# A second pair of split tensors, and a new order on ScalarE, in a two-block transformer kernel

### What does this kernel compute?

```python
def first_block(x, ...):
    h = x
    for l in range(DEPTH):
        h = h + hybrid_mixer(rms_norm(h, attn_norm[l]), positions, w_in[l], ...)
        h = h + hierarchical_moe(rms_norm(h, ffn_norm[l]), w_group[l], w_router[l], ...)
    return rms_norm(h, final_norm)

def second_block(x, ...):
    for l in range(DEPTH):
        u = x @ w_in[l]
        ...
        gates = jax.nn.sigmoid(g + b_gate[l]).reshape(B, S, N_BRANCHES, D)
        m = gates[:, :, 0] * y_a + gates[:, :, 1] * y_b + gates[:, :, 2] * y_c
        x = layer_norm(DEEPNORM_ALPHA * x + m @ w_o[l], ln1_g[l], ln1_b[l])
        h = jnp.square(jax.nn.relu(x @ w_ff1[l] + b_ff1[l]))
        x = layer_norm(DEEPNORM_ALPHA * x + h @ w_ff2[l] + b_ff2[l], ln2_g[l], ln2_b[l])
    return x
```

### Which lines change?

A pair `aside_hi`, `aside_lo` is laid over `r3` behind `mT`. The gated sums are split into it pair by pair, each after its own addition, and the first four feed-forward tiles are split into it while the first product runs. At the start ScalarE splits weights before it takes the turned input, does the sines two slabs later, and runs an activation early. At the end of the mixture ScalarE squares what VectorE has added.

```diff
+        with nc.sbuf_tensor("mT_place", [P, KD * SEQ], F32), \
+                nc.sbuf_tensor("aside_hi", [P, KD, SEQ], F32R) as aside_hi, \
+                nc.sbuf_tensor("aside_lo", [P, KD, SEQ], F32R) as aside_lo:
+
+            aside = tuple(y[(slice(None),) * 3] for y in (aside_hi, aside_lo))
...
 TensorE:
                 for _ in range(3):
-                    tokens()
-                tokens_by_tile()
+                    tokens(aside)
+                tokens_by_tile(aside)
...
+                    y = aside if i < 4 else xT
...
 ScalarE:
             def mixer1(l):
-                if l == 0:
-                    turned_hi(KD, lambda k: vec("attn_norm", KD * l + k))
-                    begin(8)
-                else:
-                    begin(8)
-                    turned_hi(KD, lambda k: vec("attn_norm", KD * l + k))
+                begin(8)
+                turned_hi(KD, lambda k: vec("attn_norm", KD * l + k))
+                slab_evac()
+                slab_evac(lambda: nc.scalar.copy(k_rope[0:MLA_QK, :], bank_a()[0:MLA_QK, 0:SEQ]).then_inc(a_free, 1))
                 if l == 0:
                     sines_and_lambda()
-                slab_evac()
-                slab_evac(lambda: nc.scalar.copy(k_rope[0:MLA_QK, :], bank_a()[0:MLA_QK, 0:SEQ]).then_inc(a_free, 1))
...
+                    for t in range(TT):
+                        for n in range(2):
+                            act.wait_ge(m["x_added"], r * (2 * TT) + 2 * t + n + 1)
+                            f(part(r2, 4896, BANK), x[:, t, n * BANK:(n + 1) * BANK], ACT.Square, scale=D ** -0.5,
+                              accum_out=sq_sums[:, t, n:n + 1])
+                            act.drain()
...
-                for _ in range(4):
+                for _ in range(3):
                     slab_evac()
-                act.wait_ge(mT_ready, l + 1)
                 for i in range(4):
-                    nc.scalar.copy(xT[0][:, 2 * i:2 * i + 2, :], mT[:, 2 * i:2 * i + 2, :]).then_inc(xT_hi, 1)
+                    if i == 2:
+                        slab_evac()
+                    act.wait_ge(mT_ready, 4 * l + i + 1)
+                    nc.scalar.copy(aside[0][:, 2 * i:2 * i + 2, :], mT[:, 2 * i:2 * i + 2, :]).then_inc(xT_hi, 1)
...
                     slab_evac(relu)
-                for i in range(3):
-                    hidden_hi(i)
+                    if 4 <= s < 12 and s % 2 == 0:
+                        hidden_hi(s // 2 - 2)
+
                 for i in range(16):
-                    if i + 3 < 16:
+                    if 4 <= i + 3 < 16:
                         hidden_hi(i + 3)
                     slab_evac()
...
             act.wait_ge(vecs_ready, 1)
+
+            f(lam[:, 0:1], vec("attn_norm", 0), ACT.Copy, scale=vec("attn_norm", 0)).then_inc(table_in, 1)
...
 VectorE:
+                            if branch == 2:
+
+                                ve.drain().then_inc(mT_ready, 1)
+                                if b:
+                                    split_lo(mT[:, 2 * b - 2:2 * b, :], 2 * b - 2, 2, aside)
...
-                ve.sem_inc(mT_ready, 1)
                 ve.sem_inc(gates_used, 1)
-                for i in range(4):
-                    split_lo(mT[:, 2 * i:2 * i + 2, :], 2 * i, 2)
+                split_lo(mT[:, 6:8, :], 6, 2, aside)
...
-                            ve.drain()
-                            squares(t, n, BANK, part(r2, 4896, BANK))
+                            ve.drain().then_inc(m["x_added"], 1)
                 ve.drain().then_inc(m["dve_done"], 1)
+                ve.wait_ge(m["act_done"], 1)
...
+                    if 5 <= s < 12 and s % 2:
+                        i = (s - 5) // 2
+                        split_lo(hT[:, 2 * i:2 * i + 2, :], 2 * i, 2, aside)
-                for i in range(16):
+                for i in range(4, 16):
                     split_lo(hT[:, 2 * i:2 * i + 2, :], 2 * (i % 4), 2)
```

More of the change, by code:

```diff
@@ L280, in build @@
         sq_parts = small[:, 16:24].rearrange("p (t i) -> p t i", t=TT)
+        sq_sums = small[:, 236:242].rearrange("p (t i) -> p t i", t=TT)
         rstd = small[:, 32:64]
@@ L346, in build @@
         x_final = sem("x_final")
-        vecs_ready = sem("vecs_ready")
+        vecs_ready, table_in = sem("vecs_ready"), sem("table_in")
         ff_read = sem("ff_read")
@@ L352, in build @@
                 "a_full", "a_free", "v_full", "v_free", "t_full", "t_free", "e_full", "e_free", "sg_ready", "exp_ready",
-                "gates_in", "hs_ready", "h_ready", "down_done", "y_free", "pe_done", "act_done", "dve_done", "turn_go")})
+                "gates_in", "hs_ready", "h_ready", "down_done", "y_free", "pe_done", "act_done", "dve_done", "turn_go",
+                "x_added")})
             moe[l]["full"] = [sem(f"moe{l}_full{i}") for i in range(SLOTS_E)]
@@ L552, in features, with tokens @@
                         done(half_read, nread.up())
-            def tokens():
+            def tokens(y=xT):
                 split_slab(KD, 256, False)
@@ L563, in tokens @@
                             last = mm3(bank[:, t * 256:(t + 1) * 256],
-                                       both(xT, ALL, i * KD // 2 + k, slice(t * P, (t + 1) * P)), both(w, ALL, k, ALL),
+                                       both(y, ALL, i * KD // 2 + k, slice(t * P, (t + 1) * P)), both(w, ALL, k, ALL),
                                        i == 0 and t == 0 and k == 0, i == 1 and k == KD // 2 - 1)
@@ L571, in tokens, with tokens_by_tile @@
                         done(half_read, nread.up())
-            def tokens_by_tile():
+            def tokens_by_tile(y):
                 split_slab(KD, 256, False)
@@ L579, in tokens_by_tile @@
                     for k in range(KD):
-                        last = mm3(bank[:, 0:256], both(xT, ALL, k, slice(t * P, (t + 1) * P)),
+                        last = mm3(bank[:, 0:256], both(y, ALL, k, slice(t * P, (t + 1) * P)),
                                    both(w[k // (KD // 2)], ALL, k % (KD // 2), ALL), k == 0, k == KD - 1)
@@ L1057, in mixer2 @@
                                 for n in range(2):
-                                    last = mm3(banks[2 * t + n], both(xT, ALL, 2 * (i % 4) + k, slice(t * P, (t + 1) * P)),
+                                    last = mm3(banks[2 * t + n], both(y, ALL, 2 * (i % 4) + k, slice(t * P, (t + 1) * P)),
                                                both(w[k], ALL, 0, slice(n * BANK, (n + 1) * BANK)), False, k == 1)
@@ L1345, in mixer2, with hidden_hi @@
                 turned_hi(KD, lambda k: None)
+                def hidden_hi(i):
+                    act.wait_ge(h_ready, 16 * l + i + 1)
+                    if i >= 8:
+                        act.wait_ge(ff_read, 15 * l + i - 3)
+                    nc.scalar.copy((aside if i < 4 else xT)[0][:, 2 * (i % 4):2 * (i % 4) + 2, :],
+                                   hT[:, 2 * i:2 * i + 2, :]).then_inc(xT_hi, 1)
                 for s in range(16):
@@ L1431, in squares, with rms_scale @@
                                         sq_parts[:, t, i:i + 1])
-            def rms_scale(parts):
+            def rms_scale(parts, sums=sq_parts):
                 ve.drain()
-                v_.tensor_reduce(ssq[:, 0:TT], sq_parts[:, :, 0:parts], AX.X, ALU.add)
+                v_.tensor_reduce(ssq[:, 0:TT], sums[:, :, 0:parts], AX.X, ALU.add)
                 ve.drain()
@@ L1462, in turned_lo, with split_lo @@
                     ve.sem_inc(v_free, 1)
-            def split_lo(src, k, n):
+            def split_lo(src, k, n, y=xT):
                 ve.wait_ge(xT_hi, n_hi.up())
-                v_.tensor_tensor(xT[1][:, k:k + n, :], src, xT[0][:, k:k + n, :].bitcast(F32),
+                v_.tensor_tensor(y[1][:, k:k + n, :], src, y[0][:, k:k + n, :].bitcast(F32),
                                  ALU.subtract).then_inc(xT_lo, 1)
@@ L1571, in angles_and_lambda @@
                 ve.sem_inc(angle_ready, 1)
+                ve.wait_ge(table_in, 1)
                 for l in range(DEPTH):
@@ L1587, in mixer1 @@
                     ve.drain().then_inc(vecs_ready, 1)
-                rms_scale(2 if l else 1)
+                if l:
+                    rms_scale(3, sq_sums)
+                else:
+                    rms_scale(1)
+                    v_.memset(sq_sums[:, :, 2], EPS1)
                 normed().then_inc(xs_ready, 1)
@@ L2045, in _ @@
                 mixture(l)
-            rms_scale(2)
+            rms_scale(3, sq_sums)
             ve.wait_ge(rows_in, 16)
```

### What did one profiled run look like?

How to read it: one execution, slowest core, us unless ns; L and a number is a source line. 1 busy time by engine, 2 the same in 40 slices (tenths; PEclk the granted TensorE clock), 3 DMA queues, 4 the chain that set the end, 5 groups by cost and what they waited for, 6 DMA issues and landing times.

```text
span 1840.4 us, 29072 instructions
## 1 busy us (share of the span) xinstructions
PE 1649.9 (90%) x11508; PEld 1372.2 (75%) x11508; DVE 748.2 (41%) x1531; ACT 679.2 (37%) x1173; POOL 795.2 (43%) x332
## 2 busy tenths in 40 slices
PE   5989899997988999869989888989799898889896
PEld 4868555447777555439988888988699888889885
DVE  4446211125446111135873344124448733441244
ACT  2443211112343111114365533544343655335442
POOL 2512000005212000018754466868588544668685
PEclk8988899998988999989999799999899988999998
DMA  7216799993218999975532244545455332445450
GB/s 243 91 69 264 293 420 420 421 421 141 92 37 330 368 421 421 420 324 184 167 122 102 92 145 185 186 153 191 137 172 172 115 115 92 143 188 185 153 190 23
DMA packets 55941, 386.86 MB, mean 210 GB/s; under 512 B 6272, under 2 KB 7680, under 8 KB 10496
## 3 DMA queue, kind: packets, MB, share of 16 engines
q1 hardware_dynamic: 55808, 385.01, 55.5%
HBM read 383.94 MB, written 1.05 MB: 209 GB/s over the span
## 4 chain that ended last, share of the span: by engine, by line
PE 77%; DVE 10%; ACT 5%; issue 3%; DVEq 2%; POOL 2%; DMA 1%; ACTq 1%; POOLq 0%; SPq 0%
PE ps_a L894 11%; PE ps_v L524 8%; PE ps_a L524 8%; PE ps_v L525 8%; PE ps_v L526 8%; PE ps_a L525 7%; PE ps_a L526 7%; PE ps_o L918 6%; PE ps_o L651 2%; POOL w_lo L2064 2%; PE ps_v L944 1%; ACT w_hi L1116 1%; ACT r L1155 1%; PE ps_v L623 1%; PE ps_v L872 1%
## 5 line engine op out<-in xcount | busy, mean ns | idle before, releaser
L2064 POOL TENSOR_TENSOR w_lo<-slabs,w_hi 128x1024 fp32r<-128x1024 f32 x328 | 795.0, 2432 | 1025.7 <-ACT w_hi L1116 730.6
L1116 ACT CAST w_hi<-slabs 128x1024 fp32r<-128x1024 f32 x328 | 340.5, 1045 | 382.5 <-PE ps_v L526 277.3
L524 PE MATMUL ps_a<-xT_hi,w_hi 128*128 128x256 f32 (+1 forms) x1360 | 394.7, 290 | 14.5 <-POOL w_lo L2064 13.8
L525 PE MATMUL ps_a<-xT_lo,w_hi 128*128 128x256 f32 (+1 forms) x1360 | 388.4, 286 | 0.0
L526 PE MATMUL ps_a<-xT_hi,w_lo 128*128 128x256 f32 (+1 forms) x1360 | 388.1, 285 | 0.0
L524 PE MATMUL ps_v<-w_hi,xT_hi 128*128 128x256 f32 (+2 forms) x768 | 252.9, 329 | 35.4 <-DVE xT_lo L1467 19.6
L524 PEld LDWEIGHTS ps_a<-xT_hi,w_hi 128*128 128x128 f32 (+1 forms) x1360 | 264.4, 194 | 21.4 <-POOL w_lo L2064 16.9
L525 PEld LDWEIGHTS ps_a<-xT_lo,w_hi 128*128 128x128 f32 (+1 forms) x1360 | 264.6, 195 | 1.5 <-issue 1.4
L526 PEld LDWEIGHTS ps_a<-xT_hi,w_lo 128*128 128x128 f32 (+1 forms) x1360 | 264.2, 194 | 0.0
L525 PE MATMUL ps_v<-w_lo,xT_hi 128*128 128x256 f32 (+2 forms) x768 | 250.7, 326 | 0.0
L526 PE MATMUL ps_v<-w_hi,xT_lo 128*128 128x256 f32 (+2 forms) x768 | 250.1, 326 | 0.0
(11 more groups left out here) (269 smaller groups left out, 2488.6 us busy)
## 6 DMA issues: line engine op xcount, KB each, us to landing
slabs<-in_weights SPq DMA_DIRECT2D x162, 1024.0 KB, 4.8
r<-in_w_gate SPq DMA_DIRECT2D x32, 1024.0 KB, 15.8
r<-in_w_up SPq DMA_DIRECT2D x32, 1024.0 KB, 16.4
slabs<-in_w_up SPq DMA_DIRECT2D x28, 1024.0 KB, 18.2
r<-in_w_down SPq DMA_DIRECT2D x28, 1024.0 KB, 18.0
slabs<-in_w_down SPq DMA_DIRECT2D x24, 1024.0 KB, 18.1
slabs<-in_w_gate SPq DMA_DIRECT2D x20, 1024.0 KB, 17.5
w_places<-in_w_gate SPq DMA_DIRECT2D x8, 1024.0 KB, 13.7
```

The costliest lines, as they stand in the source:

```text
L524: mm(o, w[0], y[0], start=start, stop=False, skip_group_check=True)
L525: mm(o, w[0], y[1], start=False, stop=False, skip_group_check=True)
L1116: nc.scalar.copy(w_hi[:, j % STAGES, 0:n].rearrange("p (k n) -> p k n", n=src.shape[2]), src).then_inc(hi_ready, 1)
L2064: nc.gpsimd.tensor_tensor(lo, src, hi.bitcast(F32), ALU.subtract).then_inc(lo_ready, 1)
```

### How long did it take before?

| | |
|---|---|
| median of 3 runs | 1839.58 us (1837.68 to 1843.77) |
| profiled execution | 1842.92 us, span 1840.4 us |
| TensorE busy (PE) | 1649.9 us, 90% |
| VectorE (DVE), ScalarE (ACT), GpSimd (POOL) busy | 748.2, 679.2, 795.2 us |
| mean granted TensorE clock | 0.94 |
| chain of waits, by engine | PE 77%, DVE 10%, ACT 5%, issue 3% |
| ScalarE's first table load | 1.28 us at 15.86 us, in the chain |
| first weight split by ScalarE | 0.94 us at 20.18 us, in the chain |
| second stop of TensorE at the start | 35.59 to 38.50 us |

### What was expected?

TensorE, busy 90% of the span, was the bound, so only its stops and the low clock after them could yield. 17 + 8 + 10 + 7 = 42 us, less 2 for new waits, gave 1800 us, range 1790 to 1813.

### What happened to the run time?

New time over old: 0.9837, so faster.

The changed kernel takes 1811.39 us (1810.83 to 1814.22, 4 runs) against 1841.67 us of the kernel before: ratio 0.9837, 95% interval 0.9808 to 0.9866, 30 us less. It lies in the range, and 11 us above the time that was predicted. The profiled execution has a span of 1812.3 us and a mean granted clock of 0.953. That span is 28.1 us shorter than before. TensorE ran the same 11508 matmuls: it stood still for 180.6 us (1812.3 less 1631.7) instead of 190.5, so 10 us of waiting went, and it was busy 18 us less. The busy time fell because fewer matmuls ran at the lower clock: the mean granted clock of the timed runs is 0.953 to 0.956, and 0.939 to 0.946 in those of the kernel before.

The account below looks back on a forecast made before the run.

Parts of the forecast that it names:

- The prediction had 17 us: Before the second feed-forward product: splitting the first four tiles beforehand removes TensorE's wait and slow matmuls, 2 x 8.4 = 17 us.
- The start, 10 us predicted: Kernel start: TensorE begins earlier, and its wait while ScalarE waits for the sines goes, with slow matmuls; together 10 us.
- its second stop: Start: TensorE stands 3 us while ScalarE waits for the sines, about 2.5 us of slow matmuls behind; both go.
- TensorE starts some 5 us earlier: Start: GpSimd's 2.36 us weight split, the 1.28 us table load and ScalarE's 0.94 us leave the chain, some 5 us.
- The ends of the mixtures, 7 us predicted: End of each mixture: squares move from VectorE to ScalarE, saving about 4.5 us, and 2.5 us in the second layer.
- With the squares on ScalarE beside the additions about 4.5 us go: Mixture's end: VectorE's additions and squares run from 411.48 to 420.50; squaring on ScalarE alongside saves about 4.5 us.
- where 2.5 us were expected: Second layer's mixture end: additions and squares hold back the load of the final gains; moving the squares saves 2.5 us.
- The sum of the branches, 8 us predicted: Sum of branches, split by pairs: half the wait and most slow matmuls go, 4 us a layer, 8 us.
- half of TensorE's wait was to go: Sum of branches: two pairs are ready, only the last pair's work follows the last matmul; half of about 4.4 us goes.
- The route named for a slower end: First feed-forward product: VectorE's and GpSimd's subtractions collide, costing TensorE 43 us; with ScalarE held up at branch sums, 1846 us; slower 0.02.

### Why was the prediction right in its direction and range, and 11 us short?

**Main cause.** The kernel got faster because TensorE no longer stops between the two feed-forward products. The kernel before with this part of the change alone, the early split of the first four hidden tiles into the second pair, took 1823.4 us, 21 us less (ratio 0.9887, interval 0.9857 to 0.9918); 16 us of it are counted in the trace of the two feed-forward stretches. The prediction had 17 us: 5.4 us of waiting and 3 us of slow matmuls in each of two layers. Right, and right for its reason: each of the two first products took in four more subtractions of VectorE, and in the first layer TensorE stayed busy for 89.94 of 90 us, with GpSimd at 76.17 and the granted clock at 1.00.

**The start, 10 us predicted.** The prediction had two parts: TensorE's first split product 5 us earlier, and its second stop, where ScalarE waited for the sines with weight splits behind it, gone, for 3 us of waiting and 2.5 us of slow matmuls. The second stop was read rightly; with ScalarE's old order put back the kernel took 1821.35 us, 10 us more by medians and 7 by ratios. The step that failed is "TensorE starts some 5 us earlier". It started at 24.31 us against 23.80 before. The splits of the first weights, moved ahead of the input, put GpSimd's three subtractions beside VectorE's norm, and two operations on 128x2 numbers took 2.2 us each instead of 0.16, the normed input 2.6 instead of 1.4. That took back the 5 us: with GpSimd made to wait for the normed input, the first product began at 18.96 us. That the term as a whole still came near 10 us is in part luck. The traces give 6.7 us up to the first long piece of attention scores (76.46 to 69.78 us), and some 2 us of that is clock: the first split matmuls came 0.12 us apart, and 0.21 us apart until 27.7 us in the trace of before, a difference that also appears between two kernels with the same start (last section).

**The ends of the mixtures, 7 us predicted.** "With the squares on ScalarE beside the additions about 4.5 us go": they did go from there, and came back as three norm operations of 2.31, 2.22 and 1.48 us, because GpSimd's weight splits now start behind the squares and not beside them. The stretch from the last expert product to the normed input was 13.3 us before and 14.2 us after, and 8.7 us with GpSimd made to wait. In the second layer, where 2.5 us were expected, the load of the final gains took 7.18 us instead of 5.75 when issued earlier (why is open), and the distance from the last expert product to its use stayed 13.8 us. With the squares put back on VectorE the kernel took 1814.28 us, no difference that can be measured.

**The sum of the branches, 8 us predicted.** Done alone it gave 2.4 us (1839.35 us, ratio 0.9987, interval 0.9973 to 1.0001, so no gain at all is not ruled out). The term was mis-sized: half of TensorE's wait was to go, and it fell from 4.5 to 3.6 us. I took VectorE to keep up with TensorE while it splits the first pairs, and each of those splits took 2.6 us or more beside GpSimd, while the last two, without it, took 1.52 us together; one addition of 2.11 us lay between.

**One mechanism for the misses.** I priced VectorE's work by durations that stood in a stretch where GpSimd was idle, or busy elsewhere, and moved GpSimd's work without asking what it would then run beside. With only GpSimd's first splits of the two first-block layers held back, the kernel took 1802.15 us, 9.2 us less than the changed one, and every slow operation of the two norms was back at 0.16 us; that shows it for the start and the first mixture's end. For the branches it is read from the durations in the trace and no run isolates it. The Trainium skill, "SBUF — State Buffer", section "Who interferes with whom", states the rule: VectorE and GpSimd share a pair of SBUF ports as an exclusive lock for a whole instruction, and VectorE needs it with two SBUF inputs (against a GpSimd instruction that reads SBUF) or in its 2-port modes. This trace agrees: beside GpSimd's subtractions, operations with two SBUF inputs took 1.5 to 2.6 us instead of 0.16 or 0.7, and the small ones ended within 0.02 us of the end of a subtraction, while an addition with one input in PSUM took 0.68 us.

**The sum.** Feed-forward 16, start 7 to 10, branches 2.4 and mixtures near 0 give 25 to 28 us of the 30 measured, against 17, 10, 8 and 7 predicted; the rest is within the intervals. So what was missing is in the main the 7 us of the mixtures and some 5 of the branches. The route named for a slower end, VectorE and GpSimd in each other's way in the first feed-forward product, named the right pair in the wrong place: that product had slack for it, the norms had none.

### What carries over to other kernels?

Before moving an engine's work earlier, look up what the other engines do in the slot it moves to: GpSimd subtractions of 2.3 us beside a chain of 0.16 us VectorE operations cost that chain a good 2 us at a link, here at two or three links in a row. Put GpSimd's bulk work beside VectorE's work from PSUM, or where VectorE has slack, and hold it back for the few microseconds of a norm that everything waits for. Work that is done ahead, so that TensorE does not stop for it, as the first tiles here, is worth the wait plus the slow matmuls behind it.

### What did the runs show that I had not expected?

- The smallest operations pay most: on 128x2 numbers 0.16 us alone and up to 2.31 us beside GpSimd, on 128x4 numbers up to 2.37 us (in the changed kernel at 59.85 us, where GpSimd's splits run beside a later norm), while operations that read PSUM kept their times.
- The same code can meet another clock. In the changed kernel's profile TensorE's first split matmuls came at 0.12 us each, the spacing of a granted clock of 1.00 (2.4 GHz). In the profile of the kernel with the squares back on VectorE, whose start differs only by one small memset, they came at 0.21 us until 27.6 us, after waits of nearly the same length (9.9 us, and then 0.7 us against 1.1). In the kernel before 0.21 us goes with a granted clock of 0.50 (1.2 GHz, 23.80 to 27.70 us); in this profile the clock column shows 1.00 there, so the level is read from the spacing alone. From the long scores piece to the first expert pieces the first took 139.2 us (69.78 to 209.02) and the second 133.8 us (70.63 to 204.45). A difference of a few microseconds between two single traces in such a stretch need not be the change's. It misled me twice: I put the new order of the start at 4 us, where 7 to 10 were measured, and the sum of the branches alone at 6.5 us, where 2.4 were.
- A load issued 1.4 us sooner after the last expert product landed no sooner: 7.18 us instead of 5.75, with the DMA engines still busy with weight slabs in both. It holds in every trace: 7.18 to 7.24 us in the three kernels that issue it early, 5.75 to 5.77 us in the four that don't.
